# One decoder layer on one core: results read ahead of neighbouring delta work, and weights split in another order

## The chip, the cores and the metric

One core of a Trainium2 chip runs the whole layer in one launch. The metric is the device time of that launch in microseconds. TensorE is called PE below (its weight loads PEld), VectorE DVE, ScalarE ACT, GpSimd POOL, SyncE SP.

## The reference, cut to what matters

The layer works on 528 tokens (16 learned meta tokens and 512 others) of width 1024, with 8 heads of 128 and an inner width of 2816.

```python
xn = rms_norm(h, norm1)
proj = xn @ w_in
q, k, v, z, b_raw, a_raw, sc_c, sc_u, sc_b, gate_a, gate_b = split_columns(proj, PROJ_WIDTHS)
qkv = jax.nn.silu(causal_depthwise_conv(jnp.concatenate([q, k, v], axis=-1), conv_qkv))
...
o = chunk_gated_delta_rule(q, k, v, g, beta)
o = rms_norm(o, o_norm) * jax.nn.silu(z.reshape(hd).astype(jnp.float32))
y_a = o.reshape(bsz, seq_len, DN_WIDTH).astype(h.dtype) @ w_dn_out
y_b = (sc_b * causal_depthwise_conv(sc_c * sc_u, conv_sc)) @ w_sc_out
mixed = jax.nn.sigmoid(gate_a) * y_a + jax.nn.sigmoid(gate_b) * y_b
h = h + mixed @ w_o
gt, up = jnp.split(rms_norm(h, norm2) @ w_gate_up, 2, axis=-1)
return h + (jax.nn.silu(gt) * up) @ w_down
```

All of it is float32. A final RMS norm follows, and the meta tokens are dropped.

## The kernel before

Every large product is cut into **blocks** of 128 output channels. `BLOCKS` lists them in the order in which they run: for each head h the seven blocks q, k, v, z, c, u, b; then the gates and the output projections (gb, sc, ga, dn, wo); then gate and up of the feed-forward part. The down projection follows in 22 x 8 tiles. A block n takes one 128 x 1024 slab of weights and eight tiles of the contraction (k = 0 to 7).

To keep float32 accuracy each product is three matmuls, high x high, low x high and high x low (`products`, L1003). So each slab is **split**: ACT copies it to the rounded `w_hi` (L425 to L429), and POOL subtracts to get `w_lo` (L321 to L327), in two halves each; the first two slabs get their low part on DVE (`first_low_weights`, L686). `w_raw` has three slots, `w_hi` and `w_lo` two. The split of block n + 1 is asked for while block n runs, and PE waits for the low half at tile 0 and at tile 4 (`wait_low`, L269 and L1228). A split waits until block n - 1 has left its slot (`block_done`).

Results alternate between two pairs of PSUM banks. `evacuate(n - 1, ...)` empties block n - 1 while block n runs: on DVE it scales z and the gates (L886, L902), scales q, k, v and starts their convolutions, multiplies u with c (L903 to L924); on ACT it takes the silu of z (L586) and the sigmoid of the gates (L590).

The delta rule is the second thread. `delta_steps` is a generator on PE, DVE, ACT and POOL alike; 28 steps belong to a head, four to a block, counted from the moment that block 4 begins (`DELTA_FROM`). Blocks c, u, b, q, k, v, z therefore hold steps 20 to 23, 24 to 27, 0 to 3, 4 to 7, 8 to 11, 12 to 15 and 16 to 19. On PE a step follows every second tile. On the other engines the loop over n has four quarters q, and each engine runs, in this order, what it finds there: the delta step, a piece of the evacuation, then the split of half 0 (quarter 1) or half 1 (quarter 2). Each engine works its list strictly in order, so an instruction that waits holds up all that stand behind it.

The steps that matter here:

- Step 0 on DVE (L750 to L771): scales the 128 x 512 product of the keys into `am`, makes `tm` (L757, L758) and its transpose `um` (L760); then the small **meta** part for the 16 meta tokens: `bv` and `bk` (`h_in`, L764 and L765), `ma` (L767), `mkdec`, `mvb` (L769, L770).
- Steps 0 to 4 on POOL: masks of `am` (`alev`), one a step; in step 1, behind a wait for `ma`, the meta masks `mt`, `mt`, `malev` (L345 to L351), which release `mt_ready`.
- Step 2 on ACT: the inverse root for the head before (L411, L412), and a copy that clears a PSUM bank (L518) behind a wait for the meta part. Step 3 on ACT: `pb` (named `h_in` in the rows).
- Step 3 on PE, at the end of block b: small matmuls `um,alev`. Step 4 on PE, in block q: waits for `pb`, `mt_ready` and the clearing, then the `cst,mt` matmul.
- Steps 20 to 23: `kd_vb` on DVE (L811) waits for PE; `vnew` on ACT (L409) waits for PE and is waited for by PE at step 22; at step 21 ACT takes the norms of the keys of the next head (`am`, L563 to L569).

At the start, `token_projections` makes the 16 token columns; DVE copies them out (`bat`, L872 to L877) and PE turns them after tile 0 of block 2 (L1240). In the c blocks ACT loads an activation table (L648).

Of the kernel before, what the change touches and what calls it, by code (L numbers as in the profile page):

```python
# [65 lines left out]
def hybrid_block_kernel(nc, h_t, w_stream, w_ba, small, consts, out):  # L66
# [5 lines left out]
    with ctx:  # L72
# [182 lines left out]
        def flat(t):  # L255
            return t[:, :, :].rearrange("p j c -> p (j c)")
# [12 lines left out]
        def wait_low(engine, n, half):  # L269
            if n < 2:  # L270
                engine.wait_ge(wlo_first, 2 * n + half + 1)
            else:
                engine.wait_ge(wlo_ready, 2 * (n - 2) + half + 1)
# [32 lines left out]
        def _(pool):  # L306
# [72 lines left out]
            for n in range(STREAM + 1):  # L379
                for q in range(4):  # L380
                    if n >= DELTA_FROM:
                        next(delta, None)
                    if q in (1, 2) and 2 <= n + 1 < STREAM:
                        split_weights(n + 1, q - 1)
                    if q == 3 and 1 <= n <= MAIN:
                        evacuate(n - 1, *BLOCKS[n - 1])
                if n not in DOWN_ENDS or DOWN_ENDS[n] == KT - 1:
                    continue
                m = DOWN_ENDS[n]
                pool.wait_ge(h2_squared, m + 1)  # L390
                if m == 0:
                    nc.gpsimd.tensor_copy(sqa[:, :], sqt[:, 0, :]).then_inc(sqf_ready, 1)
                else:
                    pool.wait_ge(sqf_ready, m)
                    nc.gpsimd.tensor_tensor(sqa[:, :], sqa[:, :], sqt[:, m % 2, :], ALU.add).then_inc(sqf_ready, 1)
# [6 lines left out]
        def _(act):  # L402
# [39 lines left out]
            copy(wba_hl[:, :, 0:16], wba[:, :].rearrange("p (k c) -> p k c", c=16)).then_inc(wba_hi_ready, 1)  # L442
            act.wait_ge(x_sums, 1)
# [52 lines left out]
            def delta_steps():  # L496
                for h in range(-1, HEADS + 1):
                    nxt = h + 1
                    for step in range(0 if h >= 0 else PRE, STEPS if h < HEADS else TRAIL):
# [16 lines left out]
                        if step == 2:  # L516
                            act.wait_ge(mkv_ready, h + 1)
                            nc.scalar.activation(dbank[2][:, 0:256].rearrange("p (a c) -> p a c", c=128),  # L518
                                                 ones.unsqueeze(1).broadcast_to([128, 2, 128]), ACT.Copy,
                                                 scale=0.0).then_inc(cleared, 1)  # L520
# [3 lines left out]
                        if 3 <= step <= 13 and step % 2:  # L524
                            l = (step - 3) // 2
                            b = LEVELS[l]
                            act.wait_ge(p_done, len(LEVELS) * h + l + 1)
                            if 1 <= l <= META_LEVELS:
                                copy(cols(mpb[:, l - 1, :], LEVELS[l - 1], 1), dbank[1][0:META, 256:264])
                            if l < MASKED:  # L530
                                ins = copy(cols(pb[:, l, :, :].rearrange("p j c -> p (j c)"), b, 1),
                                           dbank[1][:, 0:256].rearrange("p (g b) -> p g b", b=b))
                            else:
                                for rows, second, at in level_blocks(b):
                                    ins = copy(pbx[rows, :, second], compact(dbank[1])[rows, :, at])
                            ins.then_inc(pb_ready, 1)
                        if step == 4 + 2 * (META_LEVELS + 1):
                            act.wait_ge(mv_done, h + 1)
                            copy(mvnew, dbank[1][0:META, 256:384]).then_inc(mv_ready, 1)
# [88 lines left out]
            for n in range(STREAM + 1):  # L628
                chores = evacuate(n - 1, *BLOCKS[n - 1]) if 1 <= n <= MAIN else iter(())
                for q in range(4):  # L630
                    weights_first = n < MAIN and BLOCKS[n][0] == "u"
# [9 lines left out]
                    if q in (1, 2) and 2 <= n + 1 < STREAM and not weights_first and not weights_at_once:  # L641
                        split_weights(n + 1, q - 1)
# [31 lines left out]
        def _(dve):  # L674
# [11 lines left out]
            def first_low_weights(n):  # L686
                for half in range(2):
                    at = slice(512 * half, 512 * half + 512)
                    dve.wait_ge(whi_ready, 2 * n + half + 1)
                    nc.vector.tensor_tensor(w_lo[:, n % 2, at], w_raw[:, n % 3, at], w_hi[:, n % 2, at].bitcast(f32),  # L690
# [20 lines left out]
            nc.vector.tensor_tensor(pair[:, :], ident[0:32, 0:16], ident[0:32, 16:32], ALU.add).then_inc(pair_ready, 1)  # L711
            dve.wait_ge(zeroed, 1)
# [21 lines left out]
            def delta_steps():  # L734
# [3 lines left out]
                for h in range(-1, HEADS + 1):  # L738
                    nxt = h + 1
                    for step in range(0 if h >= 0 else PRE, STEPS if h < HEADS else TRAIL):  # L740
# [9 lines left out]
                        if step == 0:  # L750
# [9 lines left out]
                            nc.vector.transpose(flat(um), flat(tm)).then_inc(u_ready, 1)  # L760
                            dve.wait_ge(mpre_done, h + 1)
# [91 lines left out]
            def evacuate(n, kind, m):  # L853
                p = big[n % 2]
                dve.wait_ge(block_done, n + 1)
                if kind in ("q", "k", "v"):
# [15 lines left out]
                    if c == 0:  # L872
                        dve.wait_ge(bat_done, 1)
# [3 lines left out]
                        ins.then_inc(bat_copied, 1)  # L877
                    first = META if kind == "q" else 0
# [88 lines left out]
            for n in range(STREAM + 1):  # L967
                chores = evacuate(n - 1, *BLOCKS[n - 1]) if 1 <= n <= MAIN else iter(())
                for q in range(4):
                    if n >= DELTA_FROM:  # L970
                        next(delta, None)
                    next(chores, None)
# [27 lines left out]
        def _(pe):  # L1000
# [212 lines left out]
            for n, (kind, m) in enumerate(BLOCKS[2:], 2):  # L1213
# [13 lines left out]
                for k in range(KT):  # L1227
# [12 lines left out]
                    if n == 2 and k == 0:  # L1240
                        turn_token_projections()
# [92 lines left out]
```

## Time and profile before

| | us |
|---|---|
| median of 3 runs | 1094.49 (1093.78 to 1094.6) |
| the profiled execution | 1094.37 |
| its span, first to last instruction | 1092.4 |
| PE busy | 1063.5 |
| POOL busy | 548.0 |
| ACT busy | 423.2 |
| DVE busy | 423.1 |

The difference between the profiled execution's time and its span, 1.97 us, lies around the program. The mean granted clock of PE is 0.998. Busy time says where the work is, not what waits: PE's idle time is in the table of waits, and where it falls in the timeline, which names for each instruction the idle time of its engine before it and what ended it.

### The profile page before, as it was taken

What the parts mean: (1) busy time and instruction counts of PE and PEld (TensorE: products, weight loads), DVE (VectorE), ACT (ScalarE), POOL (GpSimd) and SP (SyncE); (2) the same over time, 40 slices, a digit from 0 to 9 for tenths busy, and PEclk for the clock granted to TensorE, in tenths of its full rate; (3) what the DMA queues carried; (4) which work ended last, traced back from release to release, by engine and by line L of the source; (5) the groups of instructions that cost most, each with busy time, mean ns of one, the idle gap of its engine ahead of it and who ended that gap; (6) DMA issues with size and microseconds to landing.
All of it is one profiled execution on the core that took longest, in us unless ns stands there. A gap on an engine that the chain in (4) does not pass through costs nothing.

```text
span 1092.4 us, 20280 instructions
## 1 busy us (share of the span) xinstructions
PE 1063.5 (97%) x8233; PEld 905.4 (83%) x8233; DVE 423.1 (39%) x770; ACT 423.2 (39%) x950; POOL 548.0 (50%) x473
## 2 busy tenths in 40 slices
PE   8999999999999999999999999999999999999997
PEld 8888898989898888878888888878888888888886
DVE  5665666757565757562311122221212121200001
ACT  6725445354545353542422333442233333232232
POOL 1352636354453636363545555656555555554553
PEclk9999999999999999999999999999999999999999
DMA  5221212221222121112252322232222332222222
GB/s 200 90 70 58 89 59 71 77 69 60 68 79 69 60 88 60 59 59 78 98 173 77 98 96 97 97 97 94 86 92 96 97 97 96 97 97 97 90 84 77
DMA packets 28811, 95.43 MB, mean 87 GB/s; under 512 B 2984, under 2 KB 5288, under 8 KB 28720
## 3 DMA queue, kind: packets, MB, share of 16 engines
q1 hardware_dynamic: 27520, 91.77, 25.6%
q10 hardware_dynamic: 1200, 2.38, 0.6%
q8 instruction: 65, 1.06, 0.4%
q14 instruction: 26, 0.21, 0.1%
HBM read 92.03 MB, written 2.11 MB: 86 GB/s over the span
## 4 chain that ended last, share of the span: by engine, by line
PE 88%; DVE 3%; POOL 3%; issue 2%; ACT 2%; DMA 1%; SPq 0%; DVEq 0%; ACTq 0%; POOLq 0%
PE bank L1002 88%; POOL w_lo L326 2%; ACT L648 1%; DVE tm L758 1%; DMA h_in<-h_t 1%; DVE am L681 1%; DVE zs L681 1%; DVE qkv L696 0%; ACT qkv L626 0%; POOL malev L313 0%; ACT x_hi L418 0%; DVE tm L681 0%; PE bank L1200 0%; DVE x_lo L684 0%; ACT vnew L409 0%
## 5 line engine op out<-in xcount | busy, mean ns | idle before, releaser
L326 POOL TENSOR_TENSOR w_lo<-w_raw,w_hi 128x512 fp32r<-128x512 f32 x318 | 420.5, 1340 | 476.7 <-ACT w_hi L409 461.6
L1002 PE MATMUL bank<-x_hi,w_hi 128*128 128x258 f32 (+2 forms) x896 | 248.1, 335 | 16.3 <-POOL w_lo L326 15.7
L1002 PE MATMUL bank<-x_hi,w_lo 128*128 128x258 f32 (+2 forms) x896 | 230.4, 315 | 0.0
L1002 PE MATMUL bank<-x_lo,w_hi 128*128 128x258 f32 (+2 forms) x896 | 228.2, 316 | 0.0
L409 ACT ACTIVATE w_hi<-w_raw 128x512 fp32r<-128x512 f32 x322 | 186.7, 617 | 93.2 <-PE bank L1002 93.2
L1002 PEld LDWEIGHTS bank<-x_hi,w_hi 128*128 128x128 f32 x896 | 146.1, 189 | 30.0 <-issue 10.4
L1002 PE MATMUL bank<-og_hi,w_hi 128*128 128x512 f32 x416 | 164.9, 396 | 0.0
L1002 PE MATMUL bank<-og_lo,w_hi 128*128 128x512 f32 x416 | 164.5, 395 | 0.0
L1002 PE MATMUL bank<-og_hi,w_lo 128*128 128x512 f32 x416 | 164.5, 395 | 0.0
L1002 PEld LDWEIGHTS bank<-x_hi,w_lo 128*128 128x128 f32 x896 | 147.4, 189 | 11.2
L1002 PEld LDWEIGHTS bank<-x_lo,w_hi 128*128 128x128 f32 x896 | 146.4, 189 | 8.9
L1002 PEld LDWEIGHTS bank<-og_lo,w_hi 128*128 128x128 f32 x416 | 78.1, 188 | 19.3 <-issue 0.2
L1002 PEld LDWEIGHTS bank<-og_hi,w_hi 128*128 128x128 f32 x416 | 78.1, 188 | 19.1 <-issue 0.2
L1002 PEld LDWEIGHTS bank<-og_hi,w_lo 128*128 128x128 f32 x416 | 78.1, 188 | 18.9
L848 DVE SCALAR_TENSOR_TENSOR cv<-raw,sm,cv 128x528 f32<-128x528 f32 (+1 forms) x72 | 73.0, 1014 | 1.6
L1002 PE MATMUL bank<-f_hi,w_hi 128*128 128x512 f32 (+1 forms) x182 | 68.9, 379 | 0.0
L1002 PE MATMUL bank<-f_lo,w_hi 128*128 128x512 f32 (+1 forms) x182 | 68.7, 378 | 0.0
L1002 PE MATMUL bank<-f_hi,w_lo 128*128 128x512 f32 (+1 forms) x182 | 68.7, 378 | 0.0
L681 DVE TENSOR_TENSOR tg<-bank,rs 128x512 f32<-128x512 f32 x22 | 15.2, 691 | 110.2 <-PE bank L1002 101.7
L1002 PE MATMUL bank<-yb_hi,w_hi 128*128 128x512 f32 x128 | 51.6, 403 | 0.0
L1002 PE MATMUL bank<-yb_lo,w_hi 128*128 128x512 f32 x128 | 50.6, 395 | 0.0
L1002 PE MATMUL bank<-yb_hi,w_lo 128*128 128x512 f32 x128 | 50.6, 395 | 0.0
(260 smaller groups left out, 1296.8 us busy)
## 6 DMA issues: line engine op xcount, KB each, us to landing
w_raw<-w_stream SPq DMA_DIRECT2D x162, 512.0 KB, 3.3
h_in<-h_t SPq DMA_DIRECT2D x4, 528.0 KB, 6.3
h<-h_t ACTq DMA_DIRECT2D x1, 2048.0 KB, 11.1
h_in<-gc_dram SPq DMA_DIRECT2D x7, 264.0 KB, 3.2
out<-h SPq DMA_DIRECT2D x4, 256.0 KB, 2.9
out<-h SPq DMA_DIRECT2D x2, 384.0 KB, 2.6
cst<-consts SPq DMA_DIRECT2D x1, 512.0 KB, 8.5
h_in<-gc_dram ACTq DMA_DIRECT2D x1, 264.0 KB, 3.0
```

Of the source, the lines that this page charges most:

```text
L326: nc.gpsimd.tensor_tensor(low_weights(n)[:, at], w_raw[:, n % 3, at], high_weights(n)[:, at].bitcast(f32), ALU.subtract).then_inc(wlo_read ...
L409: return nc.scalar.activation(to, x, ACT.Copy)
L648: nc.scalar.preload_act_table_set("natural_log_exp_and_others")
L681: return nc.vector.tensor_tensor(to, a, b, ALU.mult)
L758: nc.vector.tensor_tensor(t, const_cols(ident, 1, 0), t, ALU.subtract).then_inc(t_ready, 1)
L848: ins = nc.vector.scalar_tensor_tensor(to, xj, taps[:, j:j + 1], to, ALU.mult, ALU.add)
L1002: return nc.tensor.matmul(o, w, x, start=start, stop=stop)
```

## The change

The change gives no new arithmetic. In words:

- On DVE, the scaling of z, gb and ga is taken from PSUM ahead of the delta step of its quarter (`scale_first`).
- On ACT, in block c as already in block u, a half of the next block's weights is split ahead of the delta step of the quarter.
- On POOL, in block b, both halves of the next block's low weights are taken in quarter 1, ahead of step 1.
- On DVE, the meta part moves from step 0 to step 1, behind the first piece of the evacuation of u. On ACT, the clearing copy moves from step 2 to step 3, behind `pb`.
- Block 2's slab is split before the first norm (ACT), its low part on DVE instead of POOL; `bat` is copied after the first tap of the first convolution, and PE turns it after tile 2 instead of tile 0.

```diff
         def wait_low(engine, n, half):
-            if n < 2:
+            if n < 3:
                 engine.wait_ge(wlo_first, 2 * n + half + 1)
...
             for n in range(STREAM + 1):
+                weights_first = n < MAIN and BLOCKS[n][0] == "b"
                 for q in range(4):
+                    if q == 1 and weights_first:
+                        split_weights(n + 1, 0)
+                        split_weights(n + 1, 1)
                     if n >= DELTA_FROM:
                         next(delta, None)
-                    if q in (1, 2) and 2 <= n + 1 < STREAM:
+                    if q in (1, 2) and 3 <= n + 1 < STREAM and not weights_first:
                         split_weights(n + 1, q - 1)
...
             copy(wba_hl[:, :, 0:16], wba[:, :].rearrange("p (k c) -> p k c", c=16)).then_inc(wba_hi_ready, 1)
+            split_weights(2, 0)
+            split_weights(2, 1)
             act.wait_ge(x_sums, 1)
...
-                        if step == 2:
-                            act.wait_ge(mkv_ready, h + 1)
-                            nc.scalar.activation(dbank[2][:, 0:256].rearrange("p (a c) -> p a c", c=128),
...
                             ins.then_inc(pb_ready, 1)
+                        if step == 3:
+                            act.wait_ge(mkv_ready, h + 1)
+                            nc.scalar.activation(dbank[2][:, 0:256].rearrange("p (a c) -> p a c", c=128),
...
-                    weights_first = n < MAIN and BLOCKS[n][0] == "u"
+                    weights_first = n < MAIN and BLOCKS[n][0] in ("c", "u")
...
+                    if n >= 2:
+                        dve.wait_ge(block_done, n - 1)
                     nc.vector.tensor_tensor(w_lo[:, n % 2, at], w_raw[:, n % 3, at], w_hi[:, n % 2, at].bitcast(f32),
...
+            first_low_weights(2)
             dve.wait_ge(zeroed, 1)
...
                             nc.vector.transpose(flat(um), flat(tm)).then_inc(u_ready, 1)
+                        if step == 1:
                             dve.wait_ge(mpre_done, h + 1)
...
                     if c == 0:
+                        nc.vector.tensor_scalar(cv[:, 0, META:], raw[:, 0, 3 + META:], sm[:, last:last + 1], None,
+                                                ALU.mult).then_inc(raw_ready, 1)
+                        dve.wait_ge(raw_ready, 1)
+                        taps = convolve(0, META, sm[:, CQKV + 4 * m:CQKV + 4 * m + 4])
+                        next(taps)
                         dve.wait_ge(bat_done, 1)
...
+                scale_first = 1 <= n <= MAIN and BLOCKS[n - 1][0] in ("z", "gb", "ga")
                 for q in range(4):
+                    if q == 0 and scale_first:
+                        next(chores, None)
                     if n >= DELTA_FROM:
                         next(delta, None)
-                    next(chores, None)
+                    if q or not scale_first:
+                        next(chores, None)
...
-                    if n == 2 and k == 0:
+                    if n == 2 and k == 2:
                         turn_token_projections()
```

Three places where it moves instructions. First POOL in a block b, before; `w_lo` are the low halves of the next q, `alev` with 128x128x2 the mask of step 0, 128x64x4 that of step 2:

```order
L313 TENSOR_TENSOR alev<-am,cst 128x128x2
L313 TENSOR_TENSOR mt<-ma,cst 16x16
L348 TENSOR_TENSOR mt<-cst,mt 16x16
L313 TENSOR_TENSOR malev<-ma,cst 16x16 x3
L326 TENSOR_TENSOR w_lo<-w_raw,w_hi 128x512
L313 TENSOR_TENSOR alev<-am,cst 128x64x4
L326 TENSOR_TENSOR w_lo<-w_raw,w_hi 128x512
```

and now:

```order
L313 TENSOR_TENSOR alev<-am,cst 128x128x2
L326 TENSOR_TENSOR w_lo<-w_raw,w_hi 128x512 x2
L313 TENSOR_TENSOR mt<-ma,cst 16x16
L348 TENSOR_TENSOR mt<-cst,mt 16x16
L313 TENSOR_TENSOR malev<-ma,cst 16x16 x3
L313 TENSOR_TENSOR alev<-am,cst 128x64x4
L313 TENSOR_TENSOR alev<-am,cst 128x32x8
```

The two halves have moved from behind step 1 and from behind step 2 to just behind the mask of step 0.

Second ACT in a block c, before; `zs` and `qkv` are the silu of z and of v, `w_hi` the high halves of u:

```order
L586 ACTIVATE zs<-zs 128x512
L626 ACTIVATE qkv<-cv 128x528
L648 ACT_TABLE_LOAD
L409 ACTIVATE vnew<-bank5 128x128
L563 ACTIVATE am,h_in<-bank4 128x128 x4
L567 ACTIVATE h_in<-h_in,eps 128x4
L568 ACTIVATE h_in<-h_in 128x4
L569 ACTIVATE h_in<-h_in 128x4
L409 ACTIVATE w_hi<-w_raw 128x512 x2
```

and now:

```order
L592 ACTIVATE zs<-zs 128x512
L632 ACTIVATE qkv<-cv 128x528
L654 ACT_TABLE_LOAD
L413 ACTIVATE w_hi<-w_raw 128x512
L413 ACTIVATE vnew<-bank5 128x128
L569 ACTIVATE am,h_in<-bank4 128x128 x4
L573 ACTIVATE h_in<-h_in,eps 128x4
L574 ACTIVATE h_in<-h_in 128x4
L575 ACTIVATE h_in<-h_in 128x4
L413 ACTIVATE w_hi<-w_raw 128x512
```

One half has moved ahead of `vnew`; the other still stands behind the norms of the keys.

Third DVE in a block b, before; `h_in` with 16x1 to `mvb` is the meta part, `cv` and `raw` from bank0 and bank1 the evacuation of u:

```order
L758 TENSOR_TENSOR tm<-cst,tm 128x256
L760 STREAM_TRANSPOSE um<-tm 128x512
L681 TENSOR_TENSOR h_in<-beta,h_in 16x1 x2
L767 SCALAR_TENSOR_TENSOR ma<-bank6,h_in,mx 16x16
L769 TENSOR_SCALAR mkdec<-bank6,erev 16x128
L770 TENSOR_SCALAR mvb<-bank6,h_in 16x128
L911 SCALAR_TENSOR_TENSOR cv<-bank0,sm,cbuf 128x254
L911 SCALAR_TENSOR_TENSOR cv<-bank1,sm,cbuf 128x258
```

and now:

```order
L767 TENSOR_TENSOR tm<-cst,tm 128x256
L769 STREAM_TRANSPOSE um<-tm 128x512
L929 SCALAR_TENSOR_TENSOR cv<-bank0,sm,cbuf 128x254
L929 SCALAR_TENSOR_TENSOR cv<-bank1,sm,cbuf 128x258
L687 TENSOR_TENSOR raw<-bank0,cbuf 128x258
L687 TENSOR_TENSOR raw<-bank1,cbuf 128x258
L687 TENSOR_TENSOR h_in<-beta,h_in 16x1 x2
L777 SCALAR_TENSOR_TENSOR ma<-bank6,h_in,mx 16x16
L779 TENSOR_SCALAR mkdec<-bank6,erev 16x128
L780 TENSOR_SCALAR mvb<-bank6,h_in 16x128
```

The meta part has moved behind the four instructions of the evacuation.

## Rows read from the trace of the kernel before

**Rows 1.** Page, part 1: engine, busy us and share of the span, instructions.

```profile
PE 1063.5 (97%) x8233; PEld 905.4 (83%) x8233; DVE 423.1 (39%) x770; ACT 423.2 (39%) x950; POOL 548.0 (50%) x473
```

**Rows 2.** Waits of PE: engine, line, released by: us in total, times, longest us.

```profile
PE bank L1002 <- POOL w_lo L326: 15.7, 16, 1.7
PE bank L1002 <- ACT vnew L409: 1.3, 7, 0.2
```

**Rows 3.** Timeline, c to u: start, us, engine, line, what [idle before <-releaser].

```profile
97.91 0.35 DVE L817 SCALAR_TENSOR_TENSOR state<-state,etot,bank 128x128 f32<-128x128 f32 x1 [1.07 <-PE bank L1002]
...
99.58 0.39 PE L1002 MATMUL bank<-qdec,state 128*128 128x128 f32 x2
...
99.72 0.48 PE L1002 MATMUL bank<-x_hi,w_hi 128*128 128x258 f32 x2
...
99.85 0.35 DVE L811 SCALAR_TENSOR_TENSOR kd_vb<-bank,h_in,kd_vb 128x128 f32<-128x128 f32 x1 [1.60 <-PE bank L1002]
...
100.12 0.68 DVE L681 TENSOR_TENSOR zs<-bank,rs_mem 128x512 f32<-128x512 f32 x1
...
103.38 0.28 ACT L409 ACTIVATE vnew<-bank 128x128 f32<-128x128 f32 x1
...
103.70 0.49 PE L1002 MATMUL bank<-vnew,kd_vb 128*128 128x128 f32 x2 [0.20 <-ACT vnew L409]
...
105.25 1.13 ACT L409 ACTIVATE w_hi<-w_raw 128x512 fp32r<-128x512 f32 x2
...
105.91 0.39 PE L1002 MATMUL bank<-qdec,state 128*128 128x128 f32 x2
...
105.95 2.52 POOL L326 TENSOR_TENSOR w_lo<-w_raw,w_hi 128x512 fp32r<-128x512 f32 x2 [7.51 <-ACT w_hi L409]
...
107.36 0.49 PE L1002 MATMUL bank<-x_hi,w_hi 128*128 128x258 f32 x2 [1.07 <-POOL w_lo L326]
```

**Rows 4.** Timeline, from b to q of the next head.

```profile
117.94 1.09 POOL L313 TENSOR_TENSOR alev<-am,cst 128x256 f32<-128x256 f32 x1 [4.17 <-DVE am L681]
...
118.36 0.96 DVE L758 TENSOR_TENSOR tm<-cst,tm 128x256 f32<-128x256 f32 x1
...
119.75 0.63 ACT L412 ACTIVATE osq<-osq 128x512 f32<-128x512 f32 x1
...
119.99 0.17 DVE L681 TENSOR_TENSOR h_in<-beta,h_in 16x1 f32<-16x1 f32 x2
...
120.50 0.21 POOL L313 TENSOR_TENSOR mt<-ma,cst 16x16 f32<-16x16 f32 x1 [1.47 <-DVE ma L767]
...
120.86 0.85 DVE L911 SCALAR_TENSOR_TENSOR cv<-bank,sm,cbuf 128x254 f32<-128x254 f32 x2
...
121.51 1.26 POOL L326 TENSOR_TENSOR w_lo<-w_raw,w_hi 128x512 fp32r<-128x512 f32 x1
...
121.72 0.44 PE L1002 MATMUL bank<-um,alev 32*32 32x16 f32 x32
...
122.42 0.90 DVE L919 SCALAR_TENSOR_TENSOR cv<-raw,sm,cv 128x512 f32<-128x512 f32 x1
...
122.91 0.48 PE L1002 MATMUL bank<-x_hi,w_hi 128*128 128x258 f32 x2 [0.75 <-POOL w_lo L326]
...
124.53 0.18 PE L1002 MATMUL bank<-cst,mt 16*16 16x16 f32 x1
```

**Rows 5.** Timeline of DVE, then of POOL, later among the heads.

```profile
320.50 0.77 DVE L848 SCALAR_TENSOR_TENSOR cv<-raw,sm,cv 128x528 f32<-128x528 f32 x1
...
321.51 1.79 DVE L848 SCALAR_TENSOR_TENSOR cv<-raw,sm,cv 128x528 f32<-128x528 f32 x1
...
321.46 2.99 POOL L326 TENSOR_TENSOR w_lo<-w_raw,w_hi 128x512 fp32r<-128x512 f32 x2 [6.31 <-ACT w_hi L409]
```

**Rows 6.** Timeline of PE in block sc of channel tile 0.

```profile
488.78 0.18 PE L1002 MATMUL bank<-mpb,mt 16*16 16x8 f32 x1 [0.77 <-ACT h_in L409]
```

**Rows 7.** Timeline of PE at the first tiles of block 2.

```profile
27.49 1.25 PE L1002 MATMUL bank<-pair,xt 32*128 32x16 f32 x10 [0.25 <-issue]
```

More of the change, by code:

```diff
@@ L269, in wait_low @@
         def wait_low(engine, n, half):
-            if n < 2:
+            if n < 3:
                 engine.wait_ge(wlo_first, 2 * n + half + 1)
             else:
-                engine.wait_ge(wlo_ready, 2 * (n - 2) + half + 1)
+                engine.wait_ge(wlo_ready, 2 * (n - 3) + half + 1)
         def wait_gate_used(engine, i):
@@ L515, in delta_steps @@
                             decay_gaps(nxt)
-                        if step == 2:
-                            act.wait_ge(mkv_ready, h + 1)
-                            nc.scalar.activation(dbank[2][:, 0:256].rearrange("p (a c) -> p a c", c=128),
-                                                 ones.unsqueeze(1).broadcast_to([128, 2, 128]), ACT.Copy,
-                                                 scale=0.0).then_inc(cleared, 1)
                         if step == 4:
@@ L536, in delta_steps @@
                             ins.then_inc(pb_ready, 1)
+                        if step == 3:
+                            act.wait_ge(mkv_ready, h + 1)
+                            nc.scalar.activation(dbank[2][:, 0:256].rearrange("p (a c) -> p a c", c=128),
+                                                 ones.unsqueeze(1).broadcast_to([128, 2, 128]), ACT.Copy,
+                                                 scale=0.0).then_inc(cleared, 1)
                         if step == 4 + 2 * (META_LEVELS + 1):
@@ L640, in _ @@
                     next(chores, None)
-                    if q in (1, 2) and 2 <= n + 1 < STREAM and not weights_first and not weights_at_once:
+                    if q in (1, 2) and 3 <= n + 1 < STREAM and not weights_first and not weights_at_once:
                         split_weights(n + 1, q - 1)
@@ L877, in evacuate @@
                         ins.then_inc(bat_copied, 1)
+                        yield
+                        yield from taps
+                        return
                     first = META if kind == "q" else 0
```

## The prediction

> **What bounds the kernel now.** I read the page's busy times first, then the waits of PE, then the timeline around each wait. PE is busy 1063.5 us of the span and every other engine about half of that or less [rows 1], so only what PE loses can be won. The waits of PE say who holds it: POOL's low weights 16 times, 15.7 us in all, and ACT's `vnew` 7 times, 1.3 us [rows 2]. The timeline puts the 16 into two places in each of the eight heads: the start of block u [rows 3] and the start of the block behind b [rows 4]. `vnew` is in block c, once in each head but the first [rows 3]. Two single gaps are left that the change touches: 0.77 us for ACT's `pb` (`h_in` in the row) behind the first gate block [rows 6], and 0.25 us before the token columns are turned in block 2 [rows 7]. These five make 15.7 + 1.3 + 0.77 + 0.25 = 18.0 us.
>
> A gap costs more than the idle time shown, because a matmul's shown time overlaps its successor's. Two `qdec` groups show it: where nothing waits, the next matmul starts 99.72 - 99.58 = 0.14 us later; at the wait it starts 107.36 - 105.91 = 1.45 us later. The loss is 1.31, the idle time shown 1.07 [rows 3]. The hidden 0.24 us is certain for the eight gaps at u, 1.9 us. For the other 17 gaps I know only 0 to 0.24 each, 0 to 4.1 us; I take half, 2.0, since they end on small matmuls of other shapes. **What there is to win: 18.0 + 1.9 + 2.0 = 21.9 us, bounds 19.9 and 24.0.**
>
> **Block c to u.** Before, DVE scales z behind `kd_vb`, which waits for PE: `zs` starts at 100.12. It could follow `state`, which ends at 97.91 + 0.35 = 98.26 [rows 3]. Taken first, it is 1.86 us earlier, and `kd_vb` at 99.85 still finds DVE free: 98.26 + 0.68 = 98.94. So no engine pays for the scaling. ACT follows in order: silu of z, of v, table load, and what stood at 103.38 now stands at 101.52. There the change puts the first high half, 1.13 / 2 = 0.57 us, so it ends at 102.09. POOL follows ACT by 105.95 - (105.25 + 0.57) = 0.13 and needs 2.52 / 2 = 1.26: the first low half is there at 103.5. PE would reach u at 105.91 + 0.14 = 106.05, some 0.4 earlier without the `vnew` gap: two microseconds of slack. `vnew` itself starts at 102.1 instead of 103.38; PE asked for it 0.20 before 103.70, so it is early by more than its own 0.28. The norms of the keys still stand between `vnew` and the second half, 105.25 - 103.38 = 1.87 us: second high half 103.97 to 104.54, its low half to 105.93. It is needed only at tile 4 of u, and is there before u begins. The two edits overlap here: the earlier `zs` alone would bring the low half to 105.95 + 1.26 - 1.86 = 105.35. What is late next in this place: nothing within two microseconds. The first head, with the longest wait of 1.7 us [rows 2], has the same order; I count its gap in full.
>
> **Block b to q.** Before, POOL takes the first low half of q at 121.51, behind step 1, which waits for `ma` [rows 4]. Now both halves stand behind the mask, which ends at 117.94 + 1.09 = 119.03. The first runs to about 120.5, a microsecond and a half before PE wants it (122.91 - 0.75 = 122.16). The second needs ACT's second high half, which no longer waits behind the clearing copy: it follows the inverse root, 119.75 + 0.63 = 120.38, ends at 120.95, and POOL works from 121.08 to 122.34. So the gap of 0.75 goes, in the first head and before the gates alike.
>
> **What the change adds.** Step 1 on POOL now stands behind both halves, and on DVE the meta part stands behind the evacuation of u, 122.42 - 120.86 = 1.56 us. PE waits for `mt_ready` at step 4, which before was at 124.53 and without the gap is at 123.78 [rows 4]. From the start of DVE's `h_in` to the first `mt` are 120.50 - 119.99 = 0.51 us, and from there to the end of the masks 121.51 - 120.50 = 1.01. `h_in` can start at 119.99 + 1.56 = 121.55, so DVE would have the masks ready at 121.55 + 1.52 = 123.07, and POOL, free at 122.34, at 122.34 + 1.01 = 123.35. Both are before 123.78, by 0.4 us only. The clearing copy stands behind `pb` and needs `mvb`, at 121.55 + 0.87 = 122.42; it is no later.
>
> This slack meets the shared use of SBUF by POOL and DVE. A DVE instruction with two inputs in SBUF took 0.77 us alone and 1.79 when it came just behind the start of a `w_lo`; it ran as the first of two `w_lo` ended, and the two took 2.99 instead of 2.52 [rows 5]. The two `h_in` products have two inputs in SBUF, too, and at 121.55 the second `w_lo` runs. If they wait for its end, `h_in` starts at 122.34 and the masks are ready at 123.86: 0.08 late, 0.3 with a hidden 0.24. The convolution taps behind them on DVE (122.42 before) then run 0.8 late and could hold PE at step 5, one step on, for about as much as the slack there lacks; I have no row for that and bound it by what the meta part is late, 0 to 0.8. I take 0.3 us a head in all, 2.4 us for eight; bounds 0 and 0.75 (the gap itself), 6.0 us.
>
> The Trainium skill (SBUF — State Buffer, section Who interferes with whom) says that a DVE instruction with two SBUF inputs contends with a GpSimd instruction that reads SBUF, and that the one issued first holds the port for its whole length. The rows on `cv` and `w_lo` agree. The page names no size, so by it the small `h_in` wait as well, and the sum is my 2.4 us; if only long instructions suffered, it would be 0.
>
> **The start.** Block 2's split on ACT moves into a time in which ACT waits for PE's sums, its low half to DVE, which waits as well; POOL has two instructions fewer. `bat` is copied one tap later and turned two tiles later. All of that is worth the 0.25 us gap [rows 7], already counted, and costs nothing if the copy is ready two tiles on; if it were not, the gap stays, 0.25.
>
> **The gates.** The sigmoid of the first gate stands ahead of step 9's `pb` on ACT; its scaling on DVE moves ahead of the four instructions of step 8 that wait for PE. The 0.77 us [rows 6] are counted in full; the rest of that block has slack. No DMA is moved: SP's list is as before, and its waits come earlier.
>
> **The sum.** 21.9 won, 2.4 given back: 19.5 us. The profiled execution took 1094.37 us, 0.12 below the median of the runs shown, so the forecast is 1094.4 - 19.5 = **1074.9 us**.
>
> **The rivals.**
>
> *No new wait.* The small `h_in` are not held up, and the slack of 0.4 us suffices: 1094.4 - 21.9 = 1072.5, down to 1070.4 with the upper bound. For it: the sum of durations without contention. Against it: rows 5. Chance 0.2.
>
> *POOL keeps the port between its instructions.* Behind the mask now stands a `w_lo`, and DVE's `tm`, which was held up by the mask (0.96 us beginning at 118.36, to 119.32, just after the mask's end at 119.03 [rows 4]), would have to let 1.26 us more pass. Then transposition, evacuation and meta part are 1.26 later, the masks are ready at 123.07 + 1.26 = 124.33, 0.55 late, 0.8 with the hidden part, and the taps hold step 5 longer: 0.8 to 1.3 a head, 6.4 to 10.4 us. Time: 1094.4 - 21.9 + 8.4 = 1080.9. Against it: in rows 5 the waiting DVE instruction got in between two `w_lo`. Chance 0.1.
>
> *Slower.* POOL's step 1 now waits for ACT's second high half, and this for the inverse root, and that for PE's sums over the head before. If this half came late, every microsecond would be a microsecond at step 4. To lose 0.2% against before, the new wait must eat 21.9 + 2.2 = 24.1 us, 3.0 a head, so with the slack of 0.4 the high half must end 3.4 us after the 120.95 that the rows give. That is 124.4, and nothing in the rows moves the inverse root that far. It would then take 1096.6 us or more. Chance 0.02.
>
> *Nothing changes.* The gaps go, but PE meets another limit as soon as it runs closer to its full rate, and the time stays within 1092.3 to 1096.6. The busy time left at these rates is far below that, and nothing in the rows shows such a limit. Chance 0.02.
>
> **How the numbers follow.** The forecast case has a chance of 0.66, the first rival 0.2, the second 0.1, the last two 0.04 together. The forecast's own bounds are 1094.4 - 24.0 = 1070.4 and 1094.4 - 19.9 + 6.0 = 1080.5. The range for 8 in 10 is 1071.0 to 1080.5: it holds nearly all of the first two cases and half of the second rival. A measurement of this kernel tells 0.2%, about 2.2 us, from no change. Faster by more has 0.66 + 0.2 + 0.1 = 0.96, the same 0.02, slower 0.02.
>
> **What would show it.** In the waits of PE, the 16 waits for `w_lo` and the 7 for `vnew` should be gone, and the one for `pb` in the gate block. In the timeline, `zs` should start right behind `state`, and the first low half of u end about two microseconds before PE begins u. In block q a short wait, 0.1 to 0.3 us, should stand at `cst,mt`, released by POOL's `malev`, or at `um,alev` one step on, released by DVE. I am wrong if `w_lo` still holds PE at u or q; if `tm` in block b grows beyond its 0.96 us (the second rival); or if the wait at `cst,mt` is near 0.75 us.

## The result and the profile after

The changed kernel took 1087.43 us (median of 4, 1086.77 to 1088.53) against 1094.55 for the kernel before (1093.78 to 1094.67). The ratio is 0.9937, 95% interval 0.992 to 0.9955. So it is faster by 7 us, and not by the 19.5 that I forecast: 1087.4 lies far above 1074.9 and above the whole range (1071.0 to 1080.5). The profiled execution took 1087.92 us, its span is 1086.1 (1092.4 before), the mean granted clock of PE 0.995 (0.998).

Busy time on the page of after, part 1, answers to [rows 1]; it hardly moved:

```profile
PE 1063.2 (98%) x8233; PEld 906.8 (83%) x8233; DVE 417.1 (38%) x772; ACT 423.3 (39%) x950; POOL 553.6 (51%) x471
```

The waits of PE in after (line, released by: us in total, times, longest) answer to [rows 2]:

```profile
PE bank L1024 <- issue: 10.6, 8, 1.5
...
PE bank L1024 <- POOL malev L313: 1.4, 1, 1.4
```

The 16 waits for POOL's low weights, the seven for `vnew` and the one for `pb` are gone. (The rows left out are three single waits, 2.4, 1.0 and 0.6 us, that stand in the table of before as well.) In their place stands a new wait. The groups of instructions in after say where (busy us, mean ns | idle before and its releaser):

```profile
L1024 PE MATMUL bank<-cst,mt 16*16 16x16 f32 x16 | 1.6, 171 | 11.7 <-issue 10.3 <-POOL malev L313 1.4
...
L313 POOL TENSOR_TENSOR mt<-ma,cst 16x16 f32<-16x16 f32 x8 | 9.4, 1176 | 3.3 <-DVE ma L777 3.3
...
L348 POOL TENSOR_TENSOR mt<-cst,mt 16x16 f32<-16x16 f32 x8 | 5.6, 702 | 0.6
```

It is `cst,mt` at step 4, where I had expected 0.3 us: 1.4 to 1.5 us in each of the eight heads, 11.7 in all. (The eighth `issue` is the 0.26 us at the start.) The two rows below it hold the cause: the two `mt` products of POOL, 16 x 16 values each, took 0.21 us before and take 1.18 and 0.70 now. The first of them before is in [rows 4], the second follows it:

```profile
120.79 0.21 POOL L348 TENSOR_TENSOR mt<-cst,mt 16x16 f32<-16x16 f32 x1
```

**From c to u** the change did what was forecast. Timeline of after, to be read against [rows 3]:

```profile
96.00 0.35 DVE L827 SCALAR_TENSOR_TENSOR state<-state,etot,bank 128x128 f32<-128x128 f32 x1 [1.07 <-PE bank L1024]
...
96.27 0.68 DVE L687 TENSOR_TENSOR zs<-bank,rs_mem 128x512 f32<-128x512 f32 x1
...
99.52 0.63 ACT L413 ACTIVATE w_hi<-w_raw 128x512 fp32r<-128x512 f32 x1
100.06 0.26 ACT L413 ACTIVATE vnew<-bank 128x128 f32<-128x128 f32 x1
100.23 1.28 POOL L326 TENSOR_TENSOR w_lo<-w_raw,w_hi 128x512 fp32r<-128x512 f32 x1 [3.70 <-ACT w_hi L413]
...
101.43 0.38 PE L1024 MATMUL bank<-vnew,kd_vb 128*128 128x128 f32 x2
...
103.67 0.49 PE L1024 MATMUL bank<-x_hi,w_hi 128*128 128x258 f32 x2
```

`zs` follows `state`; the first low half ends at 101.51, 2.2 us before u begins at 103.67; `vnew` ends 1.1 us before PE takes it up.

**From b to q** the time was lost. Timeline of after, same head as [rows 4]; these rows lie 3.71 us earlier than those of before (the mask `alev` begins at 114.23 instead of 117.94):

```profile
114.23 1.09 POOL L313 TENSOR_TENSOR alev<-am,cst 128x256 f32<-128x256 f32 x1 [4.15 <-DVE am L687]
114.64 0.96 DVE L767 TENSOR_TENSOR tm<-cst,tm 128x256 f32<-128x256 f32 x1
115.28 1.49 POOL L326 TENSOR_TENSOR w_lo<-w_raw,w_hi 128x512 fp32r<-128x512 f32 x1
...
117.27 1.28 POOL L326 TENSOR_TENSOR w_lo<-w_raw,w_hi 128x512 fp32r<-128x512 f32 x1 [0.50 <-ACT w_hi L413]
117.81 0.82 DVE L687 TENSOR_TENSOR h_in<-beta,h_in 16x1 f32<-16x1 f32 x2
...
118.67 0.22 DVE L777 SCALAR_TENSOR_TENSOR ma<-bank,h_in,mx 16x16 f32<-16x16 f32 x1
...
118.97 1.18 POOL L313 TENSOR_TENSOR mt<-ma,cst 16x16 f32<-16x16 f32 x1 [0.41 <-DVE ma L777]
...
119.33 0.73 DVE L937 SCALAR_TENSOR_TENSOR cv<-raw,sm,cv 128x512 f32<-128x512 f32 x1
...
120.10 0.75 DVE L941 SCALAR_TENSOR_TENSOR cv<-raw,sm,cv 128x512 f32<-128x512 f32 x1
120.22 0.70 POOL L348 TENSOR_TENSOR mt<-cst,mt 16x16 f32<-16x16 f32 x1
120.89 0.57 POOL L313 TENSOR_TENSOR malev<-ma,cst 16x16 f32<-16x16 f32 x3
...
121.56 0.20 PE L1024 MATMUL bank<-cst,mt 16*16 16x16 f32 x2 [1.47 <-issue]
```

Read the ends. The first `mt` ends at 120.15, the first convolution tap of DVE (L937) at 120.06; the second `mt` at 120.92, the second tap (L941) at 120.85. Each `mt` seems to last until a tap is over. From the first `mt` to the end of the masks are 2.46 us (118.97 to 121.43), where before they were 1.01. That is the theory: **the taps, two SBUF inputs each, hold POOL's small products**. The rivals: the lateness of `h_in`, held by the second low half, is what makes the masks late; or POOL's two low halves do, by standing ahead of step 1.

**The clock** fell behind two of the eight new waits. PE's busy time and the granted clock by 1-us stretches behind the wait that ended at 411.32 (length, then the busy share of PE, PEld, DVE, ACT and POOL with the number of instructions; the last three columns are PEclk, DMA share, GB/s):

```profile
411.00:412.00 1.00, 0.68 (x35) 0.68 (x36) 0.04 (x1) 0.17 (x1) 1.00 (x4) 1.00 0.01 4
412.00:413.00 1.00, 1.00 (x6) 1.00 (x7) 0.97 (x2) 0.00 (x0) 1.00 (x2) 0.51 0.06 16
413.00:414.00 1.00, 1.00 (x7) 1.00 (x7) 0.70 (x2) 0.00 (x0) 1.00 (x2) 0.50 0.00 0
414.00:415.00 1.00, 1.00 (x37) 0.77 (x36) 0.00 (x0) 0.00 (x0) 0.53 (x1) 0.50 0.00 0
415.00:416.00 1.00, 1.00 (x21) 0.96 (x14) 0.00 (x0) 0.65 (x3) 0.00 (x0) 0.78 0.00 0
```

PE had waited 1.46 us for the masks, worked again for some 0.7 us at full clock, and then ran for over 3 us at 0.50, the lower of its two levels (1.2 GHz). In the chain of work the piece of matmuls from this wait to the next change of line is 37.20 us long. Behind a wait of the same length without a fall (at 238.37) the same piece is 35.82, so a fall costs 1.4 us, the two together 2.8.

### The profile page after: what moved, and what is told of

Read it like the earlier page. It is cut to its first block, busy times and chain, and to the rows that moved or that the text cites. A ratio compares the mean times of both kernels' runs of the same rounds, so it can differ in the third digit from the quotient of the medians.

```text
span 1086.1 us, 20289 instructions
## 1 busy us (share of the span) xinstructions
PE 1063.2 (98%) x8233; PEld 906.8 (83%) x8233; DVE 417.1 (38%) x772; ACT 423.3 (39%) x950; POOL 553.6 (51%) x471
## 4 chain that ended last, share of the span: by engine, by line
PE 96%; DVE 1%; issue 1%; ACT 1%; DMA 1%; POOL 0%; SPq 0%; DVEq 0%
PE bank L1024 95%; DMA h_in<-h_t 1%; DVE qkv L704 0%; ACT x_hi L422 0%; PE bank L1216 0%; PE bank L1222 0%; DVE x_lo L690 0%; DVE w_lo L698 0%; POOL mt L313 0%; DVE tm L767 0%; DVE h L1015 0%; PE bank L1229 0%; PE bank L1228 0%; DVE cv L929 0%; DVE am L687 0%
## 5 line engine op out<-in xcount | busy, mean ns | idle before, releaser
L326 POOL TENSOR_TENSOR w_lo<-w_raw,w_hi 128x512 fp32r<-128x512 f32 x316 | 415.6, 1332 | 477.5 <-ACT w_hi L413 476.4
L1024 PEld LDWEIGHTS bank<-x_hi,w_lo 128*128 128x128 f32 x896 | 148.2, 190 | 11.3
```

The costliest lines, as they stand in the source:

```text
L326: nc.gpsimd.tensor_tensor(low_weights(n)[:, at], w_raw[:, n % 3, at], high_weights(n)[:, at].bitcast(f32), ALU.subtract).then_inc(wlo_read ...
L1024: return nc.tensor.matmul(o, w, x, start=start, stop=stop)
```

## Experiments

Unless it says otherwise, an experiment is the changed kernel with the edit shown.

### What makes `mt` last: `taps_wait`

The first tap waits until POOL has finished the meta masks, so that no tap can run beside them. One line more, ahead of L937:

```diff
+                    dve.wait_ge(mt_ready, m + 1)
```

> The changed kernel with one wait more: DVE's first tap of the convolution of u waits for POOL's meta masks (mt_ready). Theory (the masks stand late because the taps, with two SBUF inputs, hold POOL's small mt instructions up: 1.18 and 0.70 us instead of 0.21 each): mt takes 0.21 again both times, the masks are ready 1.0 us after ma instead of 2.5, PE's wait of 1.47 us at cst,mt falls to 0 to 0.3 us a head, and the time to 1074 to 1078 us. Rival 1 (the masks are late only because step 1 stands behind both low halves): mt stays at 1.18 and 0.70, the wait stays, the time is 1087 or more. Rival 2 (PE waits for the clearing copy or pb, not for the masks): mt gets short, but the wait stays near 1.47 and the time near 1087.

Measured: 1076.13 us (1075.93 to 1076.36), ratio to before 0.9832 (0.9816 to 0.9849). Timeline of `taps_wait`, the place of the last but one fence:

```profile
116.77 0.82 DVE L687 TENSOR_TENSOR h_in<-beta,h_in 16x1 f32<-16x1 f32 x2
...
117.93 0.21 POOL L313 TENSOR_TENSOR mt<-ma,cst 16x16 f32<-16x16 f32 x1 [0.41 <-DVE ma L777]
...
118.22 0.21 POOL L348 TENSOR_TENSOR mt<-cst,mt 16x16 f32<-16x16 f32 x1
...
119.01 0.75 DVE L938 SCALAR_TENSOR_TENSOR cv<-raw,sm,cv 128x512 f32<-128x512 f32 x1 [0.64 <-POOL malev L313]
...
119.08 0.20 PE L1025 MATMUL bank<-cst,mt 16*16 16x16 f32 x2
```

`h_in` is held as in after (0.82), the low halves stand where they stood, and both `mt` are back at 0.21. PE no longer waits at `cst,mt`. What is late next are the taps themselves, at step 5: the waits of PE show `um` of DVE, 8 times, 1.8 us in all, 0.3 at most. One added wait on an engine with time to spare gives 11.3 us, the two falls of the clock among them: the theory holds, and the lateness of `h_in` alone is not the cause.

### The same without touching the tap: `act_b`

Here ACT splits both halves of q ahead of its delta steps, so that the second low half comes 0.5 us earlier and hardly meets `h_in`. The taps stay free.

```diff
-                    weights_first = n < MAIN and BLOCKS[n][0] in ("c", "u")
+                    weights_first = n < MAIN and BLOCKS[n][0] in ("c", "u", "b")
```

> The changed kernel with one edit: ACT splits both halves of q ahead of its delta steps in block b, so the second low half follows the first without a pause. No wait for mt_ready at the tap. The meta part is then no longer held by the second low half, and mt starts 0.54 us earlier against um,alev, by the rows of the run that has both edits. Theory (the tap holds mt): mt still takes about 1.2 us and the second mt 0.7, and the wait at cst,mt is 1.47 - 0.54 = 0.9 us in each head, 7 us in all; 1087.4 - 8 x 0.54 = 1083.1 us, down to 1080.3 if the clock does not fall in any head. Rival (the second low half, which held h_in, is what made the masks late): mt takes 0.21, no wait, 1072 to 1075 us.

Measured: 1082.96 us (1081.8 to 1083.37), ratio 0.9894 (0.9879 to 0.991). Timeline of `act_b`:

```profile
119.46 0.29 DVE L687 TENSOR_TENSOR h_in<-beta,h_in 16x1 f32<-16x1 f32 x2
...
120.08 1.18 POOL L313 TENSOR_TENSOR mt<-ma,cst 16x16 f32<-16x16 f32 x1 [0.42 <-DVE ma L777]
...
122.68 0.20 PE L1024 MATMUL bank<-cst,mt 16*16 16x16 f32 x2 [0.94 <-issue]
```

`h_in` is almost free (0.29) and the first `mt` still takes 1.18 us. In seven heads the wait went from 1.5 to 0.9 or 1.0, by the half microsecond that everything is earlier; in the first head it stayed at 1.44. The second low half is worth that, the taps are worth the rest.

### How far ahead of its start a tap holds: `pad2`

In after, `mt` began 0.36 us before the tap's shown start and was held all the same. Two more small DVE instructions between `mkdec` and `mvb` (each takes 0.25 us, its result is used by nothing) put the tap further behind `mt`.

```diff
                             nc.vector.tensor_scalar(mkdec[0:META, :], mbank[0:META, 0:128], erev[0:META, 0, h:h + 1], None, ALU.mult)
+                            nc.vector.tensor_scalar(pads[0][:, :], mbank[0:META, 0:48], erev[0:META, 0, h:h + 1], None, ALU.mult)
+                            nc.vector.tensor_scalar(pads[1][:, :], mbank[0:META, 0:48], erev[0:META, 0, h:h + 1], None, ALU.mult)
```

> The changed kernel with two DVE instructions of the meta part's kind more (16 x 48, one input in PSUM, results unused) between mkdec and mvb, so the first tap starts about 0.4 us later after ma. It tells when a tap takes the port. If it takes it when it starts: mt (begun 0.3 us after ma) is done before the tap, 0.21 us, only the second mt or the malev meet the taps, and PE's wait at cst,mt falls from 1.47 to 0.5 to 1.1 us a head, 1079 to 1084 us. If a tap that stands behind other DVE work already holds the port: mt lasts until the tap's end, 1.4 to 1.7 us, and the wait grows to 1.8 to 2.0 us, about 1091 us.

Measured, one execution: 1082.43 us. Timeline of `pad2`:

```profile
119.49 0.21 POOL L314 TENSOR_TENSOR mt<-ma,cst 16x16 f32<-16x16 f32 x1 [0.42 <-DVE ma L778]
...
119.78 1.24 POOL L349 TENSOR_TENSOR mt<-cst,mt 16x16 f32<-16x16 f32 x1
...
120.21 0.73 DVE L940 SCALAR_TENSOR_TENSOR cv<-raw,sm,cv 128x512 f32<-128x512 f32 x1
```

The time is that of the first case, but "when it starts" is not the shown start. The first `mt`, 0.72 us ahead of the tap, passes in 0.21; the second, 0.43 ahead, is held for 1.24, to the tap's end. In its 0.21 us it would have been through at 119.99, so the tap held POOL at the latest 0.22 us ahead of its shown start. The wait at `cst,mt` is 1.04 us where it was 1.47, and the clock falls behind none of them. So more work on DVE made the kernel some 5 us faster than after (one execution): 3.4 by the wait (8 x 0.43), and no falls of the clock, which cost 2.8 there. These two together are 0.7 more than the spans differ by (5.5); that is not accounted for.

### What the edits in block b are worth: `no_b`, `pool_mid`, `mid_meta_back`

`no_b` takes back all that was done in block b: POOL's order, the place of the meta part and of the clearing copy. The diff shows POOL's part:

```diff
-                weights_first = n < MAIN and BLOCKS[n][0] == "b"
+                weights_first = False
```

> The changed kernel with all of its edits in block b undone (POOL's order, the meta part and the clearing copy as before). By the accounting of the prediction the gap of 0.75 us at q is back and no wait at cst,mt: gone are the gaps at u (8 of 1.3 us), at vnew (7 of 0.2 to 0.4), the gate gap and the one at the start: 1079 to 1082 us, faster than the whole change. If the edits in block b were worth something on balance, it is slower than 1087.

Measured: 1079.43 us (1079.2 to 1079.76), ratio 0.9862 (0.9847 to 0.9877). The 0.8 us in front of q are back, as the waits of PE in `no_b` show, and still it is 8.0 us faster than the changed kernel:

```profile
PE bank L1023 <- POOL w_lo L326: 6.6, 8, 1.2
```

`pool_mid` moves only the second low half back behind step 1 of POOL; the meta part stays in step 1 on DVE.

```diff
                     if q == 1 and weights_first:
                         split_weights(n + 1, 0)
-                        split_weights(n + 1, 1)
                     if n >= DELTA_FROM:
                         next(delta, None)
+                    if q == 1 and weights_first:
+                        split_weights(n + 1, 1)
```

> The changed kernel with POOL's order in block b changed: first low half, step 1, second low half. Meta part on DVE as in the change. Theory: h_in no longer waits behind the second w_lo (0.2 us instead of 0.82), so the masks begin some 0.6 us earlier, but the taps still follow the meta part at once and hold up one or both mt; the wait at cst,mt falls from 1.47 to 0.4 to 1.0 us, the time to 1079 to 1084 us. Rival 1 (POOL's order alone): the wait goes wholly, about 1074 to 1076 us.

Measured: 1081.85 us (1081.27 to 1083.29), ratio 0.9886 (0.9871 to 0.9901). Timeline of `pool_mid`:

```profile
118.59 1.18 POOL L313 TENSOR_TENSOR mt<-ma,cst 16x16 f32<-16x16 f32 x1 [1.59 <-DVE ma L778]
...
121.19 0.20 PE L1025 MATMUL bank<-cst,mt 16*16 16x16 f32 x2 [0.87 <-issue]
```

No low half is in front of `mt` now; POOL had been idle 1.59 us. `mt` lasts 1.18 all the same. The rival that POOL's order makes the masks late falls.

`mid_meta_back` is `pool_mid` with the meta part back in step 0 of DVE, ahead of the evacuation of u, where the kernel before had it:

```diff
-                        if step == 1:
                             dve.wait_ge(mpre_done, h + 1)
```

> As pool_mid, and the meta part on DVE back in step 0, ahead of the evacuation of u. Theory: the masks are done before the taps begin and beside instructions that do not hold POOL up; no wait at w_lo and none at cst,mt; 1072 to 1076 us. If instead the gain ahead of the wait was over-counted (the hidden 0.24 us a gap not real), 1076 to 1078 us with no wait left.

Measured: 1078.86 us (1078.73 to 1078.98), ratio 0.9857 (0.9842 to 0.9871), 3 to 7 us worse than expected. `mt` takes 0.21 again, but the waits of PE show a wait that I had not expected:

```profile
PE bank L1024 <- DVE raw L688: 5.9, 8, 1.1
```

q writes to the banks that u leaves, and with the meta part ahead of it DVE leaves them too late. This is what the move of the meta part is for. In the kernel before the same limit was hidden behind the wait for the low weights: u's banks are left at 122.39 there, the low half is ready at 122.77.

### Other orders: `halves_first`, `halves_first_taps_wait`, `taps_wait_act_b`

`halves_first` lets POOL take both halves ahead of the mask, a quarter earlier, with ACT's order of `act_b`:

```diff
-                    if q == 1 and weights_first:
+                    if q == 0 and weights_first:
```

> The changed kernel with both low halves of q on POOL ahead of step 0's mask, and ACT's high halves ahead of the delta steps in block b; no wait of the taps for the masks. Theory: no w_lo runs beside h_in, so ma and the mt chain begin some 1.2 us earlier than in the changed kernel, but the taps still follow at once and mt again takes 1.18 and 0.70 us; the wait at cst,mt falls from 1.47 to 0.1 to 0.5 us: 1074 to 1079 us. If mt is 0.21 here, the taps are not what held it up: 1072 to 1074 us.

Measured: 1089.82 us (1089.11 to 1090.55), ratio 0.9952 (0.9935 to 0.9968): 11 us above what I expected, and no faster than the changed kernel (0.9937). Timeline of `halves_first`:

```profile
115.20 2.53 POOL L326 TENSOR_TENSOR w_lo<-w_raw,w_hi 128x512 fp32r<-128x512 f32 x2 [2.71 <-ACT w_hi L413]
...
116.59 1.43 DVE L687 TENSOR_TENSOR tm<-am,cst 128x256 f32<-128x256 f32 x1
...
117.70 1.04 POOL L313 TENSOR_TENSOR alev<-am,cst 128x256 f32<-128x256 f32 x1
```

The low halves now run beside `tm`, which takes 1.43 us where it took 0.43. All that follows on DVE is a microsecond later, the banks of u too (`raw`, 8 waits, 3.2 us). `mt` takes 1.18 and 0.70 again, although POOL had been idle for 3.05 us ahead of it and no low half is near: once more the taps, not POOL's order.

The same with the tap's wait:

> As halves_first, and the first tap of u waits for the masks. Theory: nothing is left for PE to wait for from block c to q: no w_lo, no cst,mt, no um: 1071 to 1074 us. If moving the halves ahead of the mask makes the mask late for um,alev (step 3), a wait of up to 0.5 us a head shows there: 1075 to 1078 us.

Measured: 1079.64 us (1079.15 to 1079.75), ratio 0.986 (0.9845 to 0.9875). That is above both of my cases; neither had a late bank of u in it. The tap's wait gives 10.2 us here, much as in `taps_wait`; the 3.2 us for `raw` and 1.8 for `um` stay.

`taps_wait_act_b` joins the edits of `taps_wait` and `act_b`.

> As taps_wait, and ACT splits the high halves of q ahead of the delta steps of block b (ahead of the inverse root), as it does in c and u. Theory: the second low half follows the first at once, h_in waits 0.5 us less behind it, everything on DVE behind it is 0.5 earlier, and the wait of 0.23 us a head at step 5 (um) goes: 1073 to 1075 us. If the step-5 wait comes from the taps themselves and not from their late start, it stays: 1076 us.

Measured: **1072.71 us** (1072.66 to 1072.91), ratio 0.9798 (0.9783 to 0.9812), the best of all, and faster than either kernel. Of the waits treated here, PE's table has left:

```profile
PE bank L1025 <- issue: 0.3, 1, 0.3
PE bank L1025 <- DVE um L810: 0.2, 1, 0.2
```

With the second low half away from `h_in` the masks are ready earlier, so the tap's wait ends earlier, and step 5 is no longer late. `act_b` is worth 4.5 us without the tap's wait and 3.4 with it; the tap's wait 11.3 and 10.3. The two overlap by 1.0 us.

### From c to u, each edit alone: `scale_only`, `c_split_only`

Both are the kernel before with one edit: the scaling ahead of the delta step (DVE), or the split ahead of it in block c (ACT).

```diff
+                scale_first = 1 <= n <= MAIN and BLOCKS[n - 1][0] in ("z", "gb", "ga")
                 for q in range(4):
+                    if q == 0 and scale_first:
+                        next(chores, None)
```

> The kernel before with one edit: DVE scales z, gb and ga ahead of the delta step. My prediction said that this alone brings the first low half of u to 105.35, with PE due at 106.05. If so: no wait for the low weights at u (9 of the 16 waits or fewer left, 6.6 us, those behind b), none for vnew, none for pb; that is 15.7 - 6.6 = 9.1 us at u, 1.3 and 0.77, with 1.9 to 3.6 us hidden: 1094.4 - 13.1 to 14.8 = 1079.6 to 1081.3 us. Rival: the split in block c is needed as well, because the first low half follows the norms of the keys too closely: a wait of 0.3 us or more stays at u in each head, 1083 us or more.

Measured: 1084.26 us (1083.47 to 1085.37), ratio 0.9911 (0.9894 to 0.9929), 3 us above what I expected: the rival holds. The waits for `vnew` and `pb` are gone, but those at u aren't. Timeline of `scale_only`, first from the first head, then from the second:

```profile
49.04 0.48 PE L1006 MATMUL bank<-x_hi,w_hi 128*128 128x258 f32 x2 [1.74 <-POOL w_lo L326]
...
101.46 0.28 ACT L409 ACTIVATE vnew<-bank 128x128 f32<-128x128 f32 x1 [0.24 <-PE bank L1006]
...
104.31 2.53 POOL L326 TENSOR_TENSOR w_lo<-w_raw,w_hi 128x512 fp32r<-128x512 f32 x2 [6.06 <-ACT w_hi L409]
...
105.24 0.39 PE L1006 MATMUL bank<-qdec,state 128*128 128x128 f32 x2
...
105.73 0.48 PE L1006 MATMUL bank<-x_hi,w_hi 128*128 128x258 f32 x2
```

In the first head the wait is what it was (1.72 before): no delta step stands ahead of `zs` there, so taking it first moves nothing. In the others u begins 0.49 us after the last `qdec` group instead of 0.14, 0.35 late, of which the profile shows 0.10 as idle; the first low half ends at 104.31 + 1.26 = 105.57. ACT does not pass the whole gain on: at `vnew` it now waits 0.24 for PE. Seven heads of 0.35 and the 2.0 of the first are 4.4 us; 3.0 to 4.7 are missing.

```diff
-                    weights_first = n < MAIN and BLOCKS[n][0] == "u"
+                    weights_first = n < MAIN and BLOCKS[n][0] in ("c", "u")
```

> The kernel before with one edit: ACT splits a half of the weights of u ahead of the delta step in block c. The first high half then stands where vnew stood, and the low half comes at 105.34, ahead of PE at 106.05: the wait at u goes (9.1 us shown, 11.0 with the hidden part). vnew starts 0.57 us later, and PE waits 0.2 + 0.57 = 0.8 us for it, 7 or 8 times: 4.0 to 5.1 us given back. Those for pb and behind b stay: 1094.4 - 11.0 + 4.0 to 5.1 = 1087.4 to 1088.5 us. Rival: PE meets the low weights later by what vnew holds it, and nothing more is lost than the 0.57 that ACT needs: the same time; if vnew's wait does not grow, 1083.4 us.

Measured: 1087.29 us (1087.02 to 1087.54), ratio 0.9937 (0.9919 to 0.9954). The waits of PE in `c_split_only`:

```profile
PE bank L1002 <- POOL w_lo L326: 6.6, 8, 1.2
...
PE bank L1002 <- ACT vnew L409: 4.9, 7, 0.7
```

All eight gaps at u are gone, and `vnew` is 0.7 us late, seven times. The edits need each other: the split clears u in all heads, and the earlier `zs` keeps `vnew` in time.

## Why the prediction was wrong

**What there was to win: right.** I put it at 21.9 us, 18.0 idle and the rest hidden behind overlapping matmuls. `taps_wait_act_b` has a span of 1070.8, 21.6 less than before, with 0.5 us of shown idle left. Its 1072.7 is the time of my first rival, in which no new wait comes. The hidden part, 0.24 us a gap, was about right too: `no_b` shows 11.1 us less idle (18.0 less 6.6 less 0.3) and a span of 1077.3, 15.1 less, so 4.0 are hidden in 16 gaps, 0.25 each. The eight gaps at q hid only 0.06: from `um,alev` to the next matmul were 1.19 us [rows 4] and are 0.38 in after, 0.81 less for 0.75 shown.

**c to u: right**, to 0.2 us: `zs` behind `state`, and the low half 2.2 us ahead of u where I had 2. The second low half does not end before u begins (103.90 against 103.67); my own figures had said so, 105.93 against 106.05 less 0.4. It cost nothing, being needed at tile 4 only. Wrong was an aside, that the earlier `zs` alone would bring the low half to 105.35, in time: I shifted the whole list of ACT by 1.86, and `scale_only` shows that ACT then meets PE at `vnew`, and that the first head gains nothing.

**b to q, the low halves and `h_in`: right.** With the 3.71 us of the two time scales added, the first half ends at 120.48 (forecast 120.5, though it took 1.49 us and not 1.26), the second begins at 120.98 (121.08), `h_in` is held to 122.34 (122.34), and the first `mt` begins at 122.68 (122.85).

**b to q, the masks: this step failed.** I took "from there to the end of the masks 1.01" from [rows 4] and carried it over. It measured 2.46. In the kernel before, the second `mt` ran beside `cv<-bank`, with one large input from PSUM, and the first beside nothing larger than `mkdec` and `mvb`; in the new order it is a tap, `cv<-raw,sm,cv`, whose large inputs both lie in SBUF. That the place of the inputs matters, and not the size of the tap, rests on this contrast, which `no_b` and `mid_meta_back` repeat (`mt` 0.21); no run changed the inputs alone. I had the rows that show such taps beside POOL [rows 5], and used them in one direction alone: POOL holds DVE. The other direction was not in the sum. The new wait is my 0.08 us plus the missing 1.45, 1.53; it shows as 1.47. In `taps_wait`, with `mt` at 0.21, the group `cst,mt` starts 0.30 us after the matmul before it, where `no_b` has 0.21: 0.09 late, close to the 0.08. That both agree so well is in part luck, since the first `mt` began 0.17 earlier than forecast, and the 0.1 us from the end of the masks to PE was not in my sum.

The Trainium skill (SBUF — State Buffer, section Who interferes with whom) says that the instruction issued first holds the port. I cited it for `h_in` and did not ask which small POOL instruction a DVE instruction would meet. The runs agree with it both ways, 0.82 us for `h_in` behind a low half and 1.18 for `mt` beside a tap, if "first" is not read from the shown starts: `mt` is shown to start 0.36 us ahead of the tap.

**The bound failed with it.** The upper end, 0.75 us a head, was the size of the old gap and the lateness of the meta part. Neither bounds what else could happen to `mt` in its new place.

**The clock** had no term. The two falls took 2.8 us.

**The whole sum again.** The 16 gaps gave 15.1 us (`no_b`). In front of q the shown idle time went from 6.6 to 11.7: 5.1 lost. The falls of the clock: 2.8 lost. That makes 7.2; the span is 6.3 shorter. The last 0.9, 0.1 a head, fit what the new wait hides: behind it the next group (`h_in,tm`) starts 0.12 us after `cst,mt` (353.66 and 353.78 in after), and without it 0.01 us after (348.09 and 348.10 in `no_b`).

**The start: wrong by 0.25**, in the way that I had named myself: by all that the rows show, the copy of `bat` was not ready. The token columns are turned two tiles later, and the same gap stands there. The profile names no releaser, but the copy (`xt<-bank` in the rows) ends 0.10 us before PE begins, in the kernel before (27.39, 27.49) as in after (28.53, 28.63):

```profile
27.77 0.76 DVE L687 TENSOR_TENSOR xt<-bank,rs_mem 32x264 f32<-32x264 f32 x2
...
28.63 1.25 PE L1024 MATMUL bank<-pair,xt 32*128 32x16 f32 x10 [0.26 <-issue]
```

The tap that now stands ahead of the copy took 1.67 us (from 26.07), beside two low halves of POOL (24.44 to 27.19).

**The other rivals.** "POOL keeps the port between its instructions" did not happen in after: `tm` in block b lasts 0.96 us as before. Nor did it in `halves_first`, where `tm` starts beside the second low half: it ends at 118.02, 0.29 us after that half, while POOL's next instruction, the mask, has begun at 117.70. DVE got in between there too. "Slower" and "nothing changes" did not come. Of the signs that I named, one came true: the wait at `cst,mt` is above 0.75.

## What to carry to other kernels

When an instruction is moved, its duration in the old place is not its duration in the new one: look up what the other engine does at that moment in the new order, in both directions, above all for small instructions on a chain that PE waits for. An order that is not forced can be worth forcing: a wait on an engine with time to spare (DVE, 38% busy) kept the taps off POOL's masks and gave 11 us. And count a removed gap with what is late next behind it; here that was the bank of u, which showed only once the low weights were early.

## What the runs showed of the hardware that I had not expected

- **A tap holds POOL before it is shown to start.** `mt` that began 0.36 us (after) and 0.43 us (`pad2`) ahead of the tap's shown start was held to the tap's end, though in its usual 0.21 us it would have been through 0.15 and 0.22 us ahead of that start; the one 0.72 us ahead was not held. When exactly the tap takes hold, and whether it does so while it stands behind `mvb` on DVE, stays open. The Trainium skill (Perfetto Trace Analysis, section Per-instruction lifecycle: what the profiler-reported window actually captures) says that the start shown for a DVE instruction is that of its execution, and that its operands are read ahead of that. The sign agrees; no run here shows the reading itself.
- **Size is no protection.** A product of 16 x 16 values lasted 1.18 us instead of 0.21, two of 16 x 1 values 0.82 instead of 0.17, until the large instruction beside them was over.
- **The clock can fall behind a short wait, but need not.** Behind waits of 1.4 to 1.5 us at `cst,mt` it fell to 0.50 in two of eight heads of after, in one of eight of `halves_first`, and in the one such head of `act_b`; in the one of `pool_mid` (1.38 us) it did not, nor behind the 1.72 us at the first u in the kernel before. Behind the waits of 1.1 us or less at this place it fell in no profiled execution. What decides among the longer ones was not settled.
